# Eight expert-weight chunks of the second and third mixture in places of their own

## What was changed

Chunks 6 to 13 of the second mixture, and of the third, leave the ring. Each has a place of its own: the context half of `X`, and seven groups of four slices of `AREA`. SyncE issues four of these loads at the start of the out-projection, three at the start of the phase of the router logits, and the eighth when the rows of zeros written in that phase have arrived. The ring's places are counted without these chunks, so that its load of chunk 14 waits for chunk 0, and that of chunk 20 for chunk 14. With two token tiles the copy of the token rows (`H2`) moves from slices 0 to 7 of `AREA` to slices 40 to 43.

```diff
+    def in_ring(self, n):
+        return n - sum(m < n for m in self.spare)
     def slot(self, n, a, b):
-        at = (n % RING) * SLOT
+        if n in self.spare:
+            return self.spare_rows[self.spare[n][0]][:, 0:a * b].rearrange("p (a b) -> p a b", a=a)
+        at = (self.in_ring(n) % RING) * SLOT
+    def use_spares(self, first):
+        for i in range(SPARES):
+            self.spare[first + i] = (i, self.spare_uses)
+        self.spare_uses += 1
+    def load_spares(self, sp, places, use):
+        for i in places:
+            n = next(m for m, at in self.spare.items() if at == (i, use))
+            src = self.chunks[n]
+            sp.dma_start(self.slot(n, src.shape[1], src.shape[2]), src).then_inc(self.spare_landed[i], 16)
     def feed(self, sp, consumed):
-        upto = min(self.fed_base + consumed + RING, len(self.chunks))
-        for n in range(self.issued, upto):
-            if n >= RING:
-                sp.wait_ge(self.released.sem, n - RING + 1)
...
+        consumed_to = self.fed_base + consumed
+        ring = [n for n in range(len(self.chunks)) if n not in self.spare]
+        while self.issued < len(ring):
+            r = self.issued
+            if r >= RING:
+                if ring[r - RING] >= consumed_to:
+                    break
+                sp.wait_ge(self.released.sem, ring[r - RING] + 1)
...
     def take(self, pe):
...
+        if n in self.spare:
+            i, use = self.spare[n]
+            pe.wait_ge(self.spare_landed[i], 16 * (use + 1))
...
-def gated_residual(K, tiles, YT, section, spread_before=False):
+def gated_residual(K, tiles, YT, section, spread_before=False, spares=None):
...
-    project(K, "output projection", 4, len(tiles), product, drain)
+    beside = ()
+    if spares is not None:
+        beside = ({"at": 0, "sync": lambda sp: K.load_spares(sp, (0, 1, 2, 3), spares)},)
+    project(K, "output projection", 4, len(tiles), product, drain, beside=beside)
...
-    H2 = rows(0, 8).rearrange("p (t a) n -> p t (a n)", a=2)
+    H2 = (rows(0, 8) if NT == 4 else rows(40, 4)).rearrange("p (t a) n -> p t (a n)", a=2)
...
     with K.phase("router logits") as block:
+        @block.sync
+        def _(sp):
+            if NT == 2:
+                K.load_spares(sp, (4, 5, 6), label - 1)
+                sp.wait_ge(K.zeros_written, K.arrived["zeros_written"] + 16)
+                K.load_spares(sp, (7,), label - 1)
...
+        K.spare_rows = [K.X[:, 0:2, :].rearrange("p a n -> p (a n)")]
+        K.spare_rows += [take(a, 4).rearrange("p a n -> p (a n)") for a in (0, 12, 52, 44, 48, 4, 28)]
...
+        K.use_spares(len(K.chunks) + RING)
         K.chunks += [pair_chunk(*(G(n, 1) for n in first_moe), *at) for at in pair_order(16, D)]
...
+        K.use_spares(len(K.chunks) + RING)
         K.chunks += [pair_chunk(*(G(n, 0) for n in second_moe), *at) for at in pair_order(32, 256)]
...
-            gated_residual(K, LAT, YT, 2)
+            gated_residual(K, LAT, YT, 2, spares=0)
...
-            gated_residual(K, LAT, YT, 2)
+            gated_residual(K, LAT, YT, 2, spares=1)
```

More of the change, by code:

```diff
@@ L32 @@
 RING = 6
+SPARES = 8
 CHUNK_COLS = SLOT // KT
@@ L68, in __init__ @@
         self.landed = [ctx.enter_context(nc.semaphore(f"weights_landed_{i}")) for i in range(RING)]
+        self.spare_landed = [ctx.enter_context(nc.semaphore(f"spare_landed_{i}")) for i in range(SPARES)]
+        self.spare = {}
         self.released = self.counted("weights_released")
@@ L91, in phase @@
             s.base, s.given = s.base + s.given, 0
+    def in_ring(self, n):
+        return n - sum(m < n for m in self.spare)
     def slot(self, n, a, b):
-        at = (n % RING) * SLOT
+        if n in self.spare:
+            return self.spare_rows[self.spare[n][0]][:, 0:a * b].rearrange("p (a b) -> p a b", a=a)
+        at = (self.in_ring(n) % RING) * SLOT
         return self.ring[:, at:at + a * b].rearrange("p (a b) -> p a b", a=a)
-    def feed(self, sp, consumed):
-        upto = min(self.fed_base + consumed + RING, len(self.chunks))
-        for n in range(self.issued, upto):
-            if n >= RING:
-                sp.wait_ge(self.released.sem, n - RING + 1)
[L105 to L108, removed]
+    def use_spares(self, first):
[7 more added lines that the diff above has]
+            sp.dma_start(self.slot(n, src.shape[1], src.shape[2]), src).then_inc(self.spare_landed[i], 16)
+    def feed(self, sp, consumed):
+        consumed_to = self.fed_base + consumed
[6 more added lines that the diff above has]
+                sp.wait_ge(self.released.sem, ring[r - RING] + 1)
+            src = self.chunks[ring[r]]
+            sp.dma_start(self.slot(ring[r], src.shape[1], src.shape[2]), src).then_inc(self.landed[r % RING], 16)
+            self.issued += 1
+        self.fed_base = consumed_to
     def take(self, pe):
@@ L113, in take @@
         self.taken += 1
-        pe.wait_ge(self.landed[n % RING], 16 * (n // RING + 1))
+        if n in self.spare:
+            i, use = self.spare[n]
+            pe.wait_ge(self.spare_landed[i], 16 * (use + 1))
+        else:
+            r = self.in_ring(n)
+            pe.wait_ge(self.landed[r % RING], 16 * (r // RING + 1))
         return self.slot(n, self.chunks[n].shape[1], self.chunks[n].shape[2])
+    spare_uses = 0
     fed_base = 0
```

## The computation

```python
def routed_moe(h2d, router_w, router_b, w_gate, w_up, w_down):      # second mixture
    aff = jax.nn.sigmoid(jnp.dot(h2d, router_w))
    ...                                    # best group, two experts in it, weights
    def expert_block(args):
        xblk, e = args
        hid = jax.nn.silu(xblk @ w_gate[e]) * (xblk @ w_up[e])
        return hid @ w_down[e]
    ...

def hierarchical_moe(h, w_rg, b_rg, w_re, b_re, w_gate, w_up, w_down):   # third mixture
    g_prob = jax.nn.softmax(t @ w_rg + b_rg, axis=-1)
    ...                                    # one group, two of its eight experts
    hid = jax.nn.silu(xb @ w_gate[e]) * (xb @ w_up[e])
    return hid @ w_down[e]
```

## Where the time went without the edit

| | |
|---|---|
| time, median of 3 runs | 2494.61 us (2490.98 to 2497.21) |
| the profiled execution: time, span | 2501.82 us, 2500.0 us |
| granted TensorE clock, mean | 0.923 of full speed |
| TensorE busy with products | 2015.4 us (81% of the span) |
| VectorE, ScalarE busy | 658.9 us (26%), 434.7 us (17%) |
| read from memory outside the core | 653.78 MB |

### Its profile

One profiled execution on the slowest core, in us unless ns is written; L12 is line 12 of the kernel. 1 busy time (PEld: TensorE's weight loads), 2 busy tenths in 40 slices (PEclk: granted clock), 3 DMA queues, 4 the chain that ended last, 5 costly groups with the idle time before them and its releaser, 6 DMA issues. The chain is left out here.

```text
span 2500.0 us, 31443 instructions
## 1 busy us (share of the span) xinstructions
PE 2015.4 (81%) x12959; PEld 1108.3 (44%) x12959; DVE 658.9 (26%) x1787; ACT 434.7 (17%) x813; POOL 81.8 (3%) x87
## 2 busy tenths in 40 slices
PE   6978977778799999999499967777777576768874
PEld 4843654557433333333185652222222254645552
DVE  1271037852201010101335530000000246341112
ACT  2141014531110001000214320000000044111110
POOL 0000000000000000000100000000000000011111
PEclk9988989989699999999798979999999887879998
DMA  7401269952499999999720029999999812149996
GB/s 283 104 18 51 68 235 363 353 177 93 155 385 364 407 380 398 393 388 397 276 85 18 19 101 422 421 421 420 420 419 421 332 55 89 68 182 407 409 409 242
DMA packets 178345, 665.41 MB, mean 266 GB/s; under 512 B 19948, under 2 KB 63761, under 8 KB 141332
## 3 DMA queue, kind: packets, MB, share of 16 engines
q1 hardware_dynamic: 163128, 625.49, 64.4%
q0 software_dynamic: 10944, 23.09, 2.5%
q10 hardware_dynamic: 4124, 14.72, 1.5%
HBM read 653.78 MB, written 26.23 MB: 272 GB/s over the span
## 5 line engine op out<-in xcount | busy, mean ns | idle before, releaser
L2291 PE MATMUL PS<-ring,AREA 128*64 128x512 f32 x1792 | 413.4, 603 | 128.1 <-DMA ring<-moe_w_down_in 40.3
L2031 PE MATMUL PS<-ring,AREA 128*32 128x512 f32 x4608 | 508.5, 596 | 0.8 <-DMA ring<-moe_w_up_in 0.8
L132 PE MATMUL PS<-ring,AREA 128*128 128x256 f32 (+2 forms) x1496 | 331.1, 384 | 8.8 <-PEq L88 8.0
L132 PEld LDWEIGHTS PS<-ring,AREA 128*128 128x128 f32 x1496 | 285.7, 192 | 53.0 <-issue 12.9
L2291 PEld LDWEIGHTS PS<-ring,AREA 128*64 128x64 f32 x1792 | 142.4, 138 | 362.5 <-issue 344.0
L2031 PEld LDWEIGHTS PS<-ring,AREA 128*32 128x32 f32 x4608 | 144.5, 110 | 327.3 <-issue 320.3
L132 PE MATMUL PS<-AREA 128*64 128x128 f32 (+5 forms) x616 | 130.8, 377 | 25.1 <-PEq L88 22.1
L2304 PE MATMUL PS<-ring,AREA 128*64 128x256 f32 x1024 | 119.8, 387 | 24.4 <-DMA ring<-w_gate_in 14.6
L132 PE MATMUL PS<-AREA,ring 128*128 128x512 f32 (+1 forms) x336 | 116.1, 507 | 1.8 <-PEq L88 1.1
L557 PE MATMUL PS<-IDENT,AREA 128*128 128x128 f32 x248 | 44.5, 359 | 87.4 <-PEq L88 87.4
L2304 PEld LDWEIGHTS PS<-ring,AREA 128*64 128x64 f32 x1024 | 84.0, 139 | 51.1 <-issue 18.5
(11 more groups left out here) (362 smaller groups left out, 1651.7 us busy)
## 6 DMA issues: line engine op xcount, KB each, us to landing
ring<-moe_w_gate_in SPq DMA_DIRECT2D x128, 1024.0 KB, 8.6
ring<-moe_w_up_in SPq DMA_DIRECT2D x128, 1024.0 KB, 10.0
ring<-moe_w_down_in SPq DMA_DIRECT2D x128, 1024.0 KB, 8.6
ring<-ada_w_in SPq DMA_DIRECT2D x48, 1024.0 KB, 10.2
ring<-w_gate_in SPq DMA_DIRECT2D x32, 1024.0 KB, 9.9
ring<-w_up_in SPq DMA_DIRECT2D x32, 1024.0 KB, 10.4
ring<-w_down_in SPq DMA_DIRECT2D x32, 1024.0 KB, 10.3
ring<-w_ada_in SPq DMA_DIRECT2D x24, 1024.0 KB, 8.7
```

What stands on the lines that cost most here:

```text
L132: ins = pe.matmul(out, left, right, start=first and i == 0, stop=last and i == len(pairs) - 1, skip_group_check=True)
L2031: ins = pe.matmul(K.PS[32 * j:32 * j + 32, bank, :], left[:, k, b * P + 32 * j:b * P + 32 * j + 32], w[i // 2][:, i % 2, half * 512:half * ...
L2291: ins = pe.matmul(K.PS[i * C:i * C + C, first_bank + half, :], left[:, (2 * c + k) * P + i * C:(2 * c + k) * P + i * C + C], pair[i][:, k, ...
```

## Measured

The edit hardly moved the run time (-0.44%).

The kernel takes 2486.26 us after the change and 2496.40 us before it (medians of ten executions each): 10.1 us less. The ratio of the two is put at 0.9956 with a 95% interval of 0.9944 to 0.9968, that is 8 to 14 us. The profiled one after the change is the fastest of its ten: 2481.69 us with a span of 2479.9 us. The profiled one before is about as long as the longest of its ten: 2501.82 us with a span of 2500.0 us.

What follows compares the result with a forecast made beforehand. The prediction took weight transfers to bound both paired mixtures, with TensorE waiting for chunks. Gains of 8.5 and 6 us less 1 us lost made 13.5 us off 2494.6, so 2481 us, range 2473 to 2490.

Steps and rivals of the forecast that it cites:

- The transfers set the pace in both mixtures: Second and third mixtures: DMA engines always busy, TensorE waits; seven second-mixture pairs arrive 5.2 us apart against 3.65 of products.
- Six ring loads start as the mixture's first six chunks are read, and then the queue stands still until chunks 14 and 15: Both mixtures: loads start as chunks 0 to 5 are read, then none until 14 and 15 are read, limiting the gain.
- Chunks 20 and 21, the first that are loaded after the standstill, come 8.5 us sooner in the second mixture: Second mixture: these chunks arrive near 1529.3 us instead of 1537.86; 8.5 us gained and kept.
- They come 6 us sooner in the third: Third mixture: chunks 20 and 21 arrive near 2264 us instead of 2270.04; 6 us gained.
- About 1 us lost where the last four loads run beside the router logits: Router logits phase: the four loads there may hold up the row writes by a microsecond or so.
- The sum: Whole kernel: 8.5 us from the second mixture plus 6 from the third less 1 lost, 13.5 us off 2494.6.

Runs made afterwards that it cites:

- second mixture's part alone: The changed kernel, but only the second mixture has its eight chunks in their own places; the third loads all through the ring: 2490.01 us against 2496.99 before.
- chunks spread out: The changed kernel with the same sixteen loads, moments and places, but holding chunks with ring chunks between them: 2463.95 us, ratio 0.9866 to the kernel before.
- third mixture's part alone: The changed kernel, but only the third mixture has its eight chunks in places of their own: 2494.71 us, ratio 0.9987 to the kernel before.

## Afterwards

### Why the prediction was right

The main cause: in both mixtures TensorE waits for weight transfers, and eight 1 MB chunks of weights, 20 us of transfers, were moved ahead of each into places of their own. But the transfers then stood still for 10.9 us in the second mixture and 15.5 in the third, because the ring gets no place back while TensorE reads eight chunks in a row that aren't in it. What is left is the gain: the one pair of traces shows the stages of the two mixtures 9.0 and 5.8 us shorter, 1.0 of the latter by a clock that rose earlier, and the medians of ten executions each are 10.1 us apart (8 to 14). With the same sixteen loads given to chunks that lie apart the standstill was gone and the gain was 33.0 us.

Point by point:

- *The transfers set the pace in both mixtures.* Right. Before the change TensorE waited for weights 89 times in the second mixture, 106.4 us in all, and 40 times in the third, 42.8 us in all. After it the old rhythm of one pair of chunks in 4.97 us, with a wait of 1.3 us in it, is back in the second mixture about 45 us after its first products.
- *Six ring loads start as the mixture's first six chunks are read, and then the queue stands still until chunks 14 and 15, the first ring chunks behind the eight, are read.* Right: the DMA share falls to 0.01 and 0.00 for ten microseconds of the second mixture, and to 0.06 to 0.08 for fifteen of the third, while TensorE is busy all or nearly all of the time, and SyncE issues the next ring loads at 1514.39 and 2240.53 us, within 0.1 us of the end of the products on these two chunks. This step kept the forecast from 40 us.
- *Chunks 20 and 21, the first that are loaded after the standstill, come 8.5 us sooner in the second mixture.* Measured 9.3 us sooner in the trace of the whole change, and 8.2 in the trace of the kernel with this mixture's part alone, which took 7.0 us less than the kernel before (4 to 11). The size holds.
- *They come 6 us sooner in the third.* 5.4 us in the trace, and 6.2 to 7.0 at the pairs behind, of which 1.0 came from a clock that rose earlier. With this part alone the kernel took 2.3 us less, with an interval from 7 less to 1 more. If a term of the sum was too large it may be this one; the runs can't settle 2 against 5.
- *About 1 us lost where the last four loads run beside the router logits.* Not in this pair of traces: from the last product of the out-projection to the first of the second mixture it is 38.8 us before and 38.9 after, and the router's 32 products took 6.98 us in both, at a granted clock of 0.50. Where they took 5.0 to 5.1 us, some of it shows: TensorE then waited 1.29 us (second mixture's part alone) and 1.55 us (chunks spread out) for the end of that phase, against 0.41 us with no load in it (third mixture's part alone). SyncE is done issuing the loads there only 5.8 to 6.1 us after the phase's start. So the cost forecast is there, some 1 us, where the router's products don't cover it. In the third mixture the same distance is 44.4 us before and 46.3 after, as the router's 32 products took 7.01 us instead of 5.24, at a clock of 0.50 in the stretch from 2165 to 2175 us; with the same loads there and the chunks spread out they took 5.23 us and the distance was 44.5, so the slower clock isn't shown to come from the loads. The write of the token rows does land later beside the loads (median 4.6 us against 3.4 ahead of the second mixture), but the gather behind it is released by VectorE's list of places, which is later still, so this costs nothing. The Trainium skill says in "DMA: Bandwidth & Descriptors", section "Issuing engines are not separate DMA queues", that transfers of all issuing engines run on the same 16 DMA engines and interleave; the later landing agrees.
- *The sum.* Forecast 13.5 us, measured 10.1, with 13.5 just inside the interval.

One pair of traces would have misled here: it shows 20.1 us, of which 5.4 lie in front of everything that was changed.

### What to carry to other kernels

Extra places for weights gain only as long as the transfers go on: where a ring is released by the reader, give the extra places to chunks spaced so that ring chunks lie between them, and the same memory and the same number of loads gave 33.0 us instead of 10.1. What moved transfers can gain is read as the transfer time moved less the idle time of the queue that appears behind it (here 20 less 10.9 and 15.5 us, against 9.0 and 5.8 measured in the stages), and the idle time can be worked out beforehand from when the reader reaches the next chunk of the ring. With the loads spread out the stages gained 16.9 and 14.0 us of the 20, and in the third mixture other waits showed. And with a small change, compare stages from a common event in the two traces, not the spans.

### What the runs showed of the hardware

The transfers of this one core, weights above all, filled 87 stretches of 5 us of the second mixture after the change (DMA share 1.00 or more): half of them moved 421 GB/s or more, and all but two between 414 and 429. The Trainium skill gives about 358 GB/s as the limit from memory for one core ("DMA: Bandwidth & Descriptors", section "Specifications"), and says below its table of measured bandwidth in the section "Bandwidth" that this is each core's part when both cores of a memory domain stream. Here one core runs the kernel, and all 87 stretches are above that figure, the lowest at 361 GB/s.

The granted clock, at its full 2.4 GHz for most of both mixtures, fell now and then, each time in one or two stretches of 5 us: after the change in five places of the second mixture (near 1545, 1720, 1770, 1830 and 1945 us), before it in two (near 1525 and 1945 us). With the chunks spread out:

```profile
1537.10 8.78 PE L2325 MATMUL PS<-ring,AREA 128*64 128x512 f32 x32 [2.40 <-DMA ring<-moe_w_down_in]
```

Two pairs took 8.78 us instead of 7.3, behind a wait of 2.40 us; the clock of the stretch from 1535 to 1540 us was 0.75. After the change the like happened behind a wait of 2.22 us at 1543.17 us (clock 0.92 and 0.73 in the stretches from 1540 and 1545 us). A wait of 2.12 us near the end of the second mixture, before the change, was followed by a pair of 3.65 us, so the length of the wait alone doesn't tell.
